# Latent attention: who scales the keys and weights the rotary part of the queries

## The chip, the cores and the metric

The kernel runs on one core of a Trainium2 chip. The metric is the device time of one execution in microseconds (us); the time of a kernel is the median of several runs. Five engines with their own instruction queues share the work: PE (TensorE, matrix products and transposes), DVE (VectorE), ACT (ScalarE), POOL (GpSimd) and SP (SyncE, which here only starts transfers). Each engine executes its instructions in the order written, and semaphores tie the engines together.

## The reference

The program is a two-layer backbone: retention and convolution, then a mixture of experts, then latent attention, then a second mixture of experts. Only the latent attention is touched. For each of 8 heads it computes queries and keys from low-rank latents, normalises each over its 192 columns, applies a weight per column, and rotates the last 64 columns by the position:

```python
def mla_project(h, w_in, q_a_g, kv_a_g, w_uq, w_ukv, qk_g_q, qk_g_k, pos):
    ...
    q = to_heads(rms_norm(c_q, q_a_g) @ w_uq, MLA_HEADS)
    kv = to_heads(rms_norm(c_kv, kv_a_g) @ w_ukv, MLA_HEADS)
    k_nope, v = kv[..., :MLA_NOPE], kv[..., MLA_NOPE:]
    ...
    k = jnp.concatenate([k_nope, k_pe], axis=-1)
    q = rms_norm(q, qk_g_q)
    k = rms_norm(k, qk_g_k)
    if pos is not None:
        q = jnp.concatenate([q[..., :MLA_NOPE], axial_rope(q[..., MLA_NOPE:], row, col)], axis=-1)
        k = jnp.concatenate([k[..., :MLA_NOPE], axial_rope(k[..., MLA_NOPE:], row, col)], axis=-1)
```

Sizes: 1024 latent tokens (8 query tiles of 128 rows) and 1280 keys (10 key tiles: latent and context), 128 plain and 64 rotary columns, all in float32. Softmax and the product with the values follow.

## The kernel before

Queries and keys are made in **steps**, one for each head and tile: 8 query steps and 10 key steps per head, 144 in all, numbered in the list `hd.steps`. A step s passes through the engines like this:

- PE, `place(s)` (L2527): transposes the finished rows of step s-2 (`la_taken`, two transposes, L2534) and multiplies out the raw rows of step s (L2543 for a query, L2549 for a key) into the same PSUM bank. Before it does so it waits until the rows of step s-2 are finished (semaphore `chain`) and until the bank is free.
- DVE, `take(s)` (L2837): copies the bank to one of three buffers `la_taken`. So one copy brings the raw rows of step s and the transposed rows of step s-2.
- ACT, `place(s)`: rounds the transposed rows to the high half (`la_kh`, `la_qh`, L2698; for a key also the values `la_vh`, L2696), then squares and sums the raw rows of step s (L2704).
- DVE, `low(s)` (L2847 and L2849 for a key, L2852 and L2854 for a query): the low halves of the rows of step s-2, after ACT's high halves.
- POOL, `step(s)`: finishes the raw rows of step s after ACT's sum. For a key: mean (L2996), norm weights times the rows (L2998), root (L3000, a power of -0.5), the rows times the root (L3003), the rotary part, made once for all heads in `la_kbase`, times the root, written twice (L3004). For a query: mean (L3008), root (L3011, kept in `hrq` and used by ACT later as the scale of the softmax), norm weights on the rotary part (L3013), rotation (L2964, L2966 twice, L2972).

The steps of the first head (`first`, `tail`) run among the projections of the latents. Those of heads 1 to 7 run one in a **slot** beside the attention of the head before: in each slot PE turns a tile of probabilities (L2572), then runs `place` of one step, then some pieces of scores (L2559), then the products with the values (L2583). In the same slot DVE runs, in this order: in 2 slots of 5 the row maximum of a block of scores (L2867, L2871); in others the reciprocal of a row sum (L2878); the low half of the turned probabilities (L2862); `take`; `low`. A head has 20 slots and 18 steps. Until the first head's steps are through, steps take turns between two PSUM banks; afterwards there is one bank, so PE's `place(s)` also waits for `take(s-1)`.

Of the kernel before, what the change touches and what calls it, by code (L numbers as in the profile page):

```python
# [2253 lines left out]
class Heads:  # L2254
# [13 lines left out]
    def __init__(self):  # L2268
        self.steps = [(kind, 0, t) for t in self.ORDER for kind in "kq" if kind == "k" or t < XT]
        for h in range(1, AH):  # L2270
            self.steps += [("q", h, t) for t in range(XT)] + [("k", h, t) for t in range(NT)]
        self.chained, n = [], 0
        for kind, _, _ in self.steps:
            n += 5 if kind == "k" else 7
            self.chained.append(n)

        at = {step[:1] + step[2:]: s for s, step in enumerate(self.steps) if step[1] == 0}
        self.first = [(at.get(("q", self.ORDER[p - 2])) if p >= 2 else None,
                       at.get(("k", self.ORDER[p - 1])) if 1 <= p <= NT else None) for p in range(NT + 2)]
        self.tail = [self.OF_HEAD + n for n in range(self.LAG)]  # L2280
        self.beside, self.up, self.pieces, self.maxed, self.scaled = {}, {}, {}, {}, {}
        for h in range(1, AH):
            for i in range(self.OF_HEAD):
                self.beside[2 * KEYT * (h - 1) - self.AHEAD + i] = self.OF_HEAD * h + self.LAG + i
            if h + 1 < AH:
                self.up[2 * KEYT * h - self.AHEAD - 1] = h + 1
        for i in range(AH * XT // 2):
            a, at = 2 * i, 5 * i - self.AHEAD
            for n, pieces in enumerate(([(a, 0)], [(a, 1)], [(a, 2), (a + 1, 0)], [(a + 1, 1)], [(a + 1, 2)])):
                self.pieces[at + n] = pieces  # L2290
            for m, done in ((a, at + 2), (a + 1, at + 4)):
                self.maxed[done + 1], self.scaled[done + 2] = m, m
# [13 lines left out]

    def make(self, s):
        return s if s < len(self.steps) else None

    def last(self, kind, h):  # L2310

# [3 lines left out]
def latent_attention(nc, io, g):  # L2315
# [4 lines left out]
    with ExitStack() as st:  # L2320
# [3 lines left out]
        def ringed(name, shape, first):  # L2324
# [43 lines left out]
        taken = tile("taken", [P, 3, 640])  # L2368
        gq, gk = tile("gq", [P, QKD]), tile("gk", [P, QKD])
        pe_in = [tile(f"pe_in{b}", [P, ROPE]) for b in range(2)]  # L2370
        kpg, qpg, ta, tb = (tile(n, [P, ROPE]) for n in ("kpg", "qpg", "ta", "tb"))
        ssq, ms, rstd = ([tile(f"{n}{b}", [P, 1]) for b in range(2)] for n in ("ssq", "ms", "rstd"))
        lss, lms, lrs = (tile(n, [P, 2]) for n in ("lss", "lms", "lrs"))
        pss, pse = tile("pss", [P, NT]), tile("pse", [P, NT])
# [13 lines left out]
        based = sem("based")  # L2388
        uq_in = sem.pair("uq_in")
        ukv_in, kvh_set, kvl_set = sem("ukv_in"), sem("kvh_set"), sem("kvl_set")  # L2390
        made, out_set, sq_set, chain, hi_set, lo_set = (sem(n) for n in (
            "made", "out_set", "sq_set", "chain", "hi_set", "lo_set"))
        scored, max_raw, max_set, exp_set, inv_set, normed = (sem(n) for n in (
            "scored", "max_raw", "max_set", "exp_set", "inv_set", "normed"))
        turned, ph_set, pl_set, summed, o_set = (sem(n) for n in ("turned", "ph_set", "pl_set", "summed", "o_set"))
# [38 lines left out]
        with nc.Block() as block:  # L2434
# [61 lines left out]
            def _(pe):  # L2496
# [29 lines left out]
                def place(s):  # L2526
                    before = s - 1 if bank(s) == bank(s - 1) else s - 2  # L2527
                    if before >= 0:
                        pe.wait_ge(out_set, before + 1)
                    turn, make = hd.turn(s), hd.make(s)  # L2530
                    if turn is not None:
                        pe.wait_ge(chain, hd.chained[turn])
                        for m, c0 in enumerate((first_col(turn), 512)):
                            last = nc.tensor.transpose(g.psum[:, bank(s), 256 + m * P:256 + (m + 1) * P],  # L2534
                                                       taken[:, turn % 3, c0:c0 + P], g.ident[:, :])
                    if make is not None:
                        kind, h, t = hd.steps[make]
# [13 lines left out]
                    last.then_inc(made, 1)  # L2551
# [234 lines left out]
            def _(dve):  # L2786
# [41 lines left out]
                def take(s):  # L2828

                    turn, make = hd.turn(s), hd.make(s)  # L2830
                    dve.wait_ge(made, s + 1)
                    if s >= 3:
                        dve.wait_ge(hi_set, s - 2)
                        if hd.steps[s - 3][0] == "k":
                            dve.wait_ge(lo_set, s - 2)
                    c = slice(256 if make is None else first_col(make), 256 if turn is None else 512)
                    nc.vector.tensor_copy(taken[:, s % 3, c], g.psum[:, bank(s), c]).then_inc(out_set, 1)  # L2837

                def low(s):
                    turn = hd.turn(s)  # L2840
# [58 lines left out]
                for p in range(NT + 2):  # L2899
                    if 1 <= p <= NT:  # L2900
                        latent_norm(p - 1)
                    if 1 <= p < NT - 1:
                        low_h(p + 1)
                    if 1 <= p < NT - 2:
                        scale(p + 2)
                    if 1 <= p <= NT:
                        low_c(p - 1)
                    if p == 0:
                        low_up(0)
                    for s in hd.first[p]:  # L2910
                        if s is not None:
                            take(s)
                            low(s)
                low_up(1)
                for s in hd.tail:
                    take(s)
                    low(s)

                for slot in hd.SLOTS:
                    if slot in hd.maxed:  # L2920
# [6 lines left out]
                    if slot in hd.beside:  # L2927
                        take(hd.beside[slot])
                        low(hd.beside[slot])
                    if slot in hd.up:  # L2930
                        low_up(hd.up[slot])

            @block.gpsimd
            def _(pool):
# [51 lines left out]
                def step(make):  # L2986
# [2 lines left out]
                    kind, h, t = hd.steps[make]  # L2989
                    b = make % 3  # L2990
                    n = hd.chained[make - 1] if make else 0
                    keys, pe, twice = taken[:, b, 0:NOPE], taken[:, b, 192:256], taken[:, b, 512:640]
                    pool.wait_ge(sq_set, make + 1)
                    settle(pool, g)
                    if kind == "k":
                        nc.gpsimd.tensor_scalar(hm[:, b:b + 1], ss[:, b:b + 1], pse[:, t:t + 1], 1.0 / QKD,  # L2996
                                                ALU.add, ALU.mult).then_inc(chain, 1)
                        nc.gpsimd.tensor_tensor(keys, keys, gq[:, 0:NOPE], ALU.mult).then_inc(chain, 1)  # L2998
                        pool.wait_ge(chain, n + 1)
                        nc.gpsimd.tensor_tensor(hr[:, b:b + 1], hm[:, b:b + 1], g.mhalf[:, 0:1], ALU.pow).then_inc(chain, 1)  # L3000
                        pool.wait_ge(chain, n + 3)
                        settle(pool, g)
                        nc.gpsimd.tensor_scalar(keys, keys, hr[:, b:b + 1], None, ALU.mult).then_inc(chain, 1)  # L3003
                        nc.gpsimd.tensor_scalar(twice.rearrange("p (c n) -> p c n", c=2),  # L3004
                                                kbase[:, t, :].unsqueeze(1).to_broadcast([P, 2, ROPE]), hr[:, b:b + 1], None,
                                                ALU.mult).then_inc(chain, 1)
                    else:
                        nc.gpsimd.tensor_scalar(hm[:, b:b + 1], ss[:, b:b + 1], 1.0 / QKD, EPS,  # L3008
                                                ALU.mult, ALU.add).then_inc(chain, 1)
                        pool.wait_ge(chain, n + 1)  # L3010
                        nc.gpsimd.tensor_tensor(hrq[h % 2][:, t:t + 1], hm[:, b:b + 1], g.mhalf[:, 0:1],  # L3011
                                                ALU.pow).then_inc(chain, 1)
                        nc.gpsimd.tensor_tensor(qpg[:, :], pe, gq[:, NOPE:], ALU.mult).then_inc(chain, 1)  # L3013
                        pool.wait_ge(chain, n + 3)
                        rope(chain, n + 3, twice, qpg[:, :], t)

                root(0)
                root(1)
# [174 lines left out]
```

## Time and profile before

| what | value |
|---|---|
| median of 3 runs | 3061.05 us (3060.86 to 3065.16) |
| profiled execution, its own time | 3058.62 us |
| its span, first to last instruction | 3056.8 us |
| mean granted TensorE clock (share of full speed) | 0.966 |
| steps of the attention, first to last transposition of `la_taken` | 1657.0 to 2248.0 us of the span |

The 1.8 us between the span and the profiled execution's own time lie around the program. Times in rows are microseconds from the start of the span. "idle 0.53 <-POOL ..." in brackets means that the engine stood still for 0.53 us ahead of this instruction, and what ended that.

### The profile page before, as it was taken

To read this page: it belongs to the slowest core of one execution; us is meant where nothing else is said; L and a number is where in the kernel's file an instruction comes from. 1 tells how busy PE (TensorE), PEld (TensorE's weight loads), DVE (VectorE), ACT (ScalarE), POOL (GpSimd) and SP (SyncE) were. 2 spreads that over 40 slices of the span, in tenths; PEclk is the share of its full clock that TensorE was granted. 3 is DMA by queue.
4 is the path that set the end of the run, shared out by engine and by line. 5 is a ranking of instruction groups with operands and counts; after the bars stand their busy time and mean duration, and the time that the engine had idled before them with its cause. 6 is when DMAs were issued, how large, how long until landed. Compare 5 with 4: busy or idle time off the path is not lost. (4 is left out here: it accounts for less than half of the span.)

```text
span 3056.8 us, 47849 instructions
## 1 busy us (share of the span) xinstructions
PE 2830.2 (93%) x16950; PEld 2259.5 (74%) x16950; DVE 2123.8 (69%) x2557; ACT 1569.5 (51%) x2232; POOL 734.9 (24%) x1256
## 2 busy tenths in 40 slices
PE   7999997689599999999987989999998949999998
PEld 4767886678277777777767878888887738888887
DVE  4577945745677677776755457777765589999997
ACT  3212214533155555555544456676674237777775
POOL 1000003800011121221205765665620001111111
PEclk9999998889699999999998999999999979999999
DMA  6366315444787787887862000000012489999995
GB/s 243 131 213 209 124 55 220 138 145 159 319 346 289 293 296 291 293 304 293 307 213 81 18 10 25 17 18 19 8 67 104 145 322 386 396 389 398 396 395 188
DMA packets 129983, 631.45 MB, mean 207 GB/s; under 512 B 15057, under 2 KB 29521, under 8 KB 71090
## 3 DMA queue, kind: packets, MB, share of 16 engines
q1 hardware_dynamic: 117554, 591.87, 50.5%
q0 software_dynamic: 12288, 37.75, 4.9%
q8 instruction: 81, 1.33, 0.2%
q14 instruction: 60, 0.49, 0.0%
HBM read 563.41 MB, written 66.16 MB: 206 GB/s over the span
## 5 line engine op out<-in xcount | busy, mean ns | idle before, releaser
L2172 DVE TENSOR_TENSOR ex_wlo<-ring,ex_whi 128x2048 fp32r<-128x2048 f32 x384 | 877.7, 2290 | 228.5 <-ACT ex_whi L2101 223.2
L2101 ACT CAST ex_whi<-ring 128x2048 fp32r<-128x2048 f32 x384 | 727.6, 1904 | 260.7 <-PE psum L2066 207.8
L2066 PE MATMUL psum<-ex_whi,ex_xh 128*128 128x512 f32 x1024 | 403.8, 394 | 4.5 <-DVE ex_xl L2186 4.5
L2066 PE MATMUL psum<-ex_whi,ex_xl 128*128 128x512 f32 x1024 | 399.4, 390 | 0.0
L2066 PE MATMUL psum<-ex_wlo,ex_xh 128*128 128x512 f32 x1024 | 398.7, 389 | 0.0
L2066 PEld LDWEIGHTS psum<-ex_whi,ex_xh 128*128 128x128 f32 x1024 | 192.3, 188 | 49.9 <-issue 11.5
L481 PE MATMUL psum<-fr_whi,fr_hh 128*128 128x512 f32 x560 | 222.0, 398 | 5.4 <-DVE fr_hl L666 2.5
L2066 PEld LDWEIGHTS psum<-ex_whi,ex_xl 128*128 128x128 f32 x1024 | 192.2, 188 | 40.8
L2066 PEld LDWEIGHTS psum<-ex_wlo,ex_xh 128*128 128x128 f32 x1024 | 192.4, 188 | 38.5
L481 PE MATMUL psum<-fr_wlo,fr_hh 128*128 128x512 f32 x560 | 217.4, 390 | 0.7 <-DVE fr_wlo L672 0.7
L481 PE MATMUL psum<-fr_whi,fr_hl 128*128 128x512 f32 x560 | 217.4, 390 | 0.0
L2066 PE MATMUL psum<-ex_whi,ex_hh 128*128 128x512 f32 x512 | 209.4, 409 | 0.0
L2066 PE MATMUL psum<-ex_whi,ex_hl 128*128 128x512 f32 x512 | 200.7, 392 | 0.0
L2066 PE MATMUL psum<-ex_wlo,ex_hh 128*128 128x512 f32 x512 | 199.9, 390 | 0.0
L727 DVE SCALAR_TENSOR_TENSOR conv_y<-conv_u,fr_taps,conv_y 128x1295 f32<-128x1295 f32 x120 | 179.9, 1563 | 0.0
L1969 POOL DMA_INDIRECT x_d<-ex_yc,idx_s x16 | 25.7, 1604 | 606.0 <-DVE ex_yc L2214 606.0
L1969 POOL DMA_INDIRECT out_x<-ring,idx_x x16 | 52.3, 3270 | 478.3 <-DVE ring L2207 478.3
L2559 PE MATMUL psum<-la_kh,la_qh 128*128 128x512 f32 (+1 forms) x384 | 146.9, 386 | 0.2
L2862 DVE TENSOR_TENSOR la_pTl<-psum,la_pTh 128x512 fp32r<-128x512 f32 x160 | 110.2, 689 | 48.2 <-ACT la_pTh L2711 43.6
L2559 PE MATMUL psum<-la_kl,la_qh 128*128 128x512 f32 (+1 forms) x384 | 137.1, 357 | 0.0
L2837 DVE COPY la_taken<-psum 128x448 f32<-128x448 f32 (+2 forms) x146 | 94.6, 648 | 47.1 <-PE psum L2549 28.7
L481 PEld LDWEIGHTS psum<-fr_whi,fr_hh 128*128 128x128 f32 x560 | 105.0, 188 | 26.5 <-DVE fr_hl L666 2.7
(327 smaller groups left out, 6031.6 us busy)
## 6 DMA issues: line engine op xcount, KB each, us to landing
ring<-in_moe_w SPq DMA_DIRECT2D x384, 1024.0 KB, 8.6
fr_raw<-in_mod_w SPq DMA_DIRECT2D x24, 1024.0 KB, 5.1
rec_d<-fr_work SPq DMA_DIRECT2D x72, 256.0 KB, 2.6
rest_w<-in_mod_w SPq DMA_DIRECT2D x16, 1024.0 KB, 20.2
fr_raw<-in_ev_w_in SPq DMA_DIRECT2D x14, 1024.0 KB, 6.0
ring<-rec_d SPq DMA_DIRECT2D x10, 1024.0 KB, 15.9
h_d<-ring SPq DMA_DIRECT2D x18, 512.0 KB, 3.0
fr_arena<-in_mod_w SPq DMA_DIRECT2D x8, 1024.0 KB, 12.0
```

The lines of the kernel that those rows point to most:

```text
L481: last = nc.tensor.matmul(g.psum[:, bank(s), :], pairs[n][0][t][:, 4 * b + k, :], pairs[n][1][m % 3][:, k, :], start=(b == 0 and i == 0), ...
L727: nc.vector.scalar_tensor_tensor(conv.y[:, j, :], us, w, conv.y[:, j, :], ALU.mult, ALU.add).then_inc(conv_set[j], 1)
L1969: pool.indirect_dma_start(dst, bass.IndirectOffsetOnAxis(ap=idx[:, e:e + 1], axis=0), src[:, :], None, compute_op=ALU.add).then_inc(done, 16)
L2066: last = nc.tensor.matmul(g.psum[:, 2 + i % 2, :], x[:, 4 * b + k, :], w[n][:, k, :], start=(b == 0 and k == 0 and first == 0), stop=(b == ...
L2101: nc.scalar.copy(whi[m % RING][:, :, :], slot(i)[:, 4 * b:4 * b + 4, :]).then_inc(hi_set, 1)
L2172: nc.vector.tensor_tensor(wlo[n][:, :, :], slot(i)[:, 4 * b:4 * b + 4, :], whi[n][:, :, :].bitcast(F32), ALU.subtract).then_inc(lo_set, 1)
L2559: last = nc.tensor.matmul(score_bank(n, c), q, k[s][:, m, k0:k1], start=(i == 0), stop=(i == len(products) - 1))
L2837: nc.vector.tensor_copy(taken[:, s % 3, c], g.psum[:, bank(s), c]).then_inc(out_set, 1)
L2862: nc.vector.tensor_tensor(pTl[tile % 2][:, :], g.psum[:, turn_bank(tile), :], pTh[tile % 2][:, :].bitcast(F32), ALU.subtract).then_inc(pl_ ...
```

## The change

For a key step, POOL keeps only the mean and the root. The rows times weights and root become one instruction on DVE, and the rotary part times the root a second one; both stand in a new function `scale_keys`, called for step s-1 right after `take(s)` and `low(s)`. PE waits for a new semaphore `k_scaled` ahead of the transposition of a key. For a query step, DVE multiplies the 64 rotary columns by their weights as it takes them from PSUM; POOL rotates first and does mean and root afterwards, and from the second head on PE waits for the rotation alone.

```diff
         for kind, _, _ in self.steps:
-            n += 5 if kind == "k" else 7
+            n += 2 if kind == "k" else 6
...
                     if turn is not None:
-                        pe.wait_ge(chain, hd.chained[turn])
+                        kind, h, t = hd.steps[turn]
+                        if kind == "k":
+                            pe.wait_ge(k_scaled, hd.keys(turn))
+                        else:
+                            pe.wait_ge(chain, hd.chained[turn] - (2 if h else 0))
...
                     c = slice(256 if make is None else first_col(make), 256 if turn is None else 512)
+                    if make is not None and hd.steps[make][0] == "q":
+                        nc.vector.tensor_tensor(taken[:, s % 3, 512:512 + ROPE], g.psum[:, bank(s), 192:256],
+                                                gq[:, NOPE:], ALU.mult)
                     nc.vector.tensor_copy(taken[:, s % 3, c], g.psum[:, bank(s), c]).then_inc(out_set, 1)
+
+                def scale_keys(s):
+                    if s < 0 or s >= len(hd.steps) or hd.steps[s][0] != "k":
+                        return
+                    t, b = hd.steps[s][2], s % 3
+                    keys, twice = taken[:, b, 0:NOPE], taken[:, b, 512:640]
+                    dve.wait_ge(chain, hd.chained[s])
+                    nc.vector.scalar_tensor_tensor(keys, keys, hr[:, b:b + 1], gq[:, 0:NOPE], ALU.mult, ALU.mult)
+                    nc.vector.tensor_scalar(twice.rearrange("p (c n) -> p c n", c=2),
+                                            kbase[:, t, :].unsqueeze(1).to_broadcast([P, 2, ROPE]), hr[:, b:b + 1], None,
+                                            ALU.mult).then_inc(k_scaled, 1)
...
                         take(hd.beside[slot])
                         low(hd.beside[slot])
+                        scale_keys(hd.beside[slot] - 1)
...
                     if kind == "k":
...
-                        nc.gpsimd.tensor_tensor(keys, keys, gq[:, 0:NOPE], ALU.mult).then_inc(chain, 1)
...
-                        nc.gpsimd.tensor_scalar(keys, keys, hr[:, b:b + 1], None, ALU.mult).then_inc(chain, 1)
-                        nc.gpsimd.tensor_scalar(twice.rearrange("p (c n) -> p c n", c=2),
-                                                kbase[:, t, :].unsqueeze(1).to_broadcast([P, 2, ROPE]), hr[:, b:b + 1], None,
-                                                ALU.mult).then_inc(chain, 1)
                     else:
+                        rope(chain, n, twice, twice[:, 0:ROPE], t)
...
-                        nc.gpsimd.tensor_tensor(qpg[:, :], pe, gq[:, NOPE:], ALU.mult).then_inc(chain, 1)
-                        pool.wait_ge(chain, n + 3)
-                        rope(chain, n + 3, twice, qpg[:, :], t)
```

How the instructions stand on DVE in one slot with a key step, and the start of the next, in the middle of a head. Names are those of the list above; lines of the changed kernel are other lines (L2884 is the low half of the probabilities, L2848 the copy of `take`, L2869 and L2871 the two of `low`, L2856 and L2857 those of `scale_keys`, L2889 the row maximum). Before:

```order
L2862 TENSOR_TENSOR la_pTl_9528<-psum,la_pTh_9526 128x512
L2837 COPY la_taken<-psum 128x512
L2847 TENSOR_TENSOR la_vl_9517<-la_taken,la_vh_9515 128x128
L2849 TENSOR_TENSOR la_kl_9513<-la_taken,la_kh_9511 128x2x128
L2867 TENSOR_REDUCE ring<-psum 128x1
```

Now:

```order
L2884 TENSOR_TENSOR la_pTl_9528<-psum,la_pTh_9526 128x512
L2848 COPY la_taken<-psum 128x512
L2869 TENSOR_TENSOR la_vl_9517<-la_taken,la_vh_9515 128x128
L2871 TENSOR_TENSOR la_kl_9513<-la_taken,la_kh_9511 128x2x128
L2856 SCALAR_TENSOR_TENSOR la_taken<-la_taken,ring,la_gq 128x128
L2857 TENSOR_SCALAR la_taken<-la_kbase,ring 128x128
L2889 TENSOR_REDUCE ring<-psum 128x1
```

The two new instructions come last in the slot, behind the low half `la_kl`, and they finish the key of the step before.

On POOL, a key step followed by a query step. Before:

```order
L2996 TENSOR_SCALAR ring<-ring,la_pse 128x1
L2998 TENSOR_TENSOR la_taken<-la_taken,la_gq 128x128
L3000 TENSOR_TENSOR ring<-ring,mhalf 128x1
L3003 TENSOR_SCALAR la_taken<-la_taken,ring 128x128
L3004 TENSOR_SCALAR la_taken<-la_kbase,ring 128x128
L3008 TENSOR_SCALAR ring<-ring 128x1
L3011 TENSOR_TENSOR ring<-ring,mhalf 128x1
L3013 TENSOR_TENSOR la_qpg<-la_taken,la_gq 128x64
L2964 TENSOR_TENSOR la_ta<-la_qpg,la_cs 128x64
L2966 TENSOR_TENSOR la_tb<-la_qpg,la_cs 128x2x16 x2
L2972 TENSOR_TENSOR la_taken<-la_ta,la_tb 128x128
```

Now (L3021 and L3024 are mean and root of the key, L2989 to L2997 the rotation, L3027 and L3030 mean and root of the query):

```order
L3021 TENSOR_SCALAR ring<-ring,la_pse 128x1
L3024 TENSOR_TENSOR ring<-ring,mhalf 128x1
L2989 TENSOR_TENSOR la_ta<-la_taken,la_cs 128x64
L2991 TENSOR_TENSOR la_tb<-la_taken,la_cs 128x2x16 x2
L2997 TENSOR_TENSOR la_taken<-la_ta,la_tb 128x128
L3027 TENSOR_SCALAR ring<-ring 128x1
L3030 TENSOR_TENSOR ring<-ring,mhalf 128x1
```

Three of five instructions of a key step and one of seven of a query step have left POOL, and the rotation stands ahead of the root.

## Rows read from the trace of the kernel before

**Rows 1.** The page's first part: busy time of each engine over the span.

```profile
PE 2830.2 (93%) x16950; PEld 2259.5 (74%) x16950; DVE 2123.8 (69%) x2557; ACT 1569.5 (51%) x2232; POOL 734.9 (24%) x1256
```

**Rows 2.** Waits from 1600 to 2300 us: who for whom, total, times, longest.

```profile
PE psum L2534 <- POOL la_taken L3004: 18.1, 25, 4.3
PE psum L2534 <- POOL la_taken L2972: 9.5, 6, 3.0
DVE la_vl L2847 <- ACT la_kh L2698: 61.6, 80, 1.5
```

**Rows 3.** Busy time by stretch: one head's key steps, and a stretch of head 1.

```profile
core 0: us, PE busy (x) PEld busy (x) DVE busy (x) ACT busy (x) POOL busy (x), PEclk, DMA share, GB/s
1934.00:1967.00 33.00, 31.82 (x200) 27.30 (x199) 24.22 (x50) 24.63 (x59) 22.63 (x48) 1.00 0.03 9
1780.00:1800.00 20.00, 15.35 (x85) 12.90 (x84) 11.43 (x25) 11.95 (x30) 13.25 (x35) 0.91 0.01 2
```

**Rows 4.** Groups of instructions on POOL: count, busy us, mean ns, idle before.

```profile
L3003 POOL TENSOR_SCALAR la_taken<-la_taken,ring 128x128 f32<-128x128 f32 x80 | 49.1, 613 | 16.8 <-POOL ring L3000 16.8
L3004 POOL TENSOR_SCALAR la_taken<-la_kbase,ring 128x128 f32<-128x128 f32 x80 | 48.5, 606 | 0.0
L2998 POOL TENSOR_TENSOR la_taken<-la_taken,la_gq 128x128 f32<-128x128 f32 x80 | 36.5, 456 | 0.0
L3011 POOL TENSOR_TENSOR ring<-ring,mhalf 128x1 f32<-128x1 f32 x64 | 35.4, 553 | 5.3
L3013 POOL TENSOR_TENSOR la_qpg<-la_taken,la_gq 128x64 f32<-128x64 f32 x64 | 20.6, 322 | 0.0
```

**Rows 5.** Timeline, one key slot without row maximum: start, duration, instruction, idle ahead.

```profile
1948.13 0.42 DVE L2849 TENSOR_TENSOR la_kl<-la_taken,la_kh 128x256 fp32r<-128x256 f32 x1
...
1948.43 0.41 PE L2534 MATMUL psum<-ident,la_taken 128*128 128x128 f32 x2 [0.53 <-POOL la_taken L3004]
...
1949.60 0.69 DVE L2837 COPY la_taken<-psum 128x512 f32<-128x512 f32 x1 [0.20 <-PE psum L2549]
...
1950.96 0.29 DVE L2847 TENSOR_TENSOR la_vl<-la_taken,la_vh 128x128 fp32r<-128x128 f32 x1 [0.67 <-ACT la_kh L2698]
...
1951.17 0.42 DVE L2849 TENSOR_TENSOR la_kl<-la_taken,la_kh 128x256 fp32r<-128x256 f32 x1
```

**Rows 6.** Timeline, the next slot, with a row maximum.

```profile
1951.50 1.49 DVE L2867 TENSOR_REDUCE ring<-psum 128x1 f32<-128x1280 f32 x1
...
1955.52 0.42 DVE L2849 TENSOR_TENSOR la_kl<-la_taken,la_kh 128x256 fp32r<-128x256 f32 x1
```

**Rows 7.** Timeline, the two ends of the ten key steps of one head (head 3).

```profile
1933.90 0.29 DVE L2854 TENSOR_TENSOR la_qh<-la_taken,la_qh 64x128 fp32r<-64x128 f32 x1
...
1934.84 0.38 PE L2534 MATMUL psum<-ident,la_taken 128*128 128x128 f32 x2
...
1938.24 0.42 DVE L2849 TENSOR_TENSOR la_kl<-la_taken,la_kh 128x256 fp32r<-128x256 f32 x1
...
1966.12 0.41 PE L2534 MATMUL psum<-ident,la_taken 128*128 128x128 f32 x2
...
1967.87 0.62 DVE L2837 COPY la_taken<-psum 128x448 f32<-128x448 f32 x1 [0.43 <-PE psum L2543]
```

**Rows 8.** The nearest DVE instructions in size and kind: min/median/max ns, or mean.

```profile
L2815 DVE SCALAR_TENSOR_TENSOR la_early<-la_early,la_lrs x10: 477/480/539, 1633.2 to 1747.6; 128x256 f32<-128x256 f32 x10
L2893 DVE TENSOR_SCALAR la_gq<-la_gq 128x192 f32<-128x192 f32 x1 | 0.3, 252 | 0.0
L2852 DVE TENSOR_TENSOR la_ql<-la_taken,la_qh x64: 291/293/544, 1669.7 to 2215.3; 128x128 fp32r<-128x128 f32 x64
```

**Rows 9.** Timeline of PE among the first head's last steps, at the lower clock.

```profile
1752.50 0.63 PE L2534 MATMUL psum<-ident,la_taken 128*128 128x128 f32 x2
...
1753.97 0.28 PE L2549 MATMUL psum<-la_ukvh,la_ckl 128*128 128x256 f32 x1
...
1757.29 0.64 PE L2534 MATMUL psum<-ident,la_taken 128*128 128x128 f32 x2 [3.04 <-POOL la_taken L2972]
```

More of the change, by code:

```diff
@@ L2308, in make, with keys @@
         return s if s < len(self.steps) else None
+    def keys(self, s):
+        return sum(1 for kind, _, _ in self.steps[:s + 1] if kind == "k")
     def last(self, kind, h):
@@ L2370, in latent_attention @@
         pe_in = [tile(f"pe_in{b}", [P, ROPE]) for b in range(2)]
-        kpg, qpg, ta, tb = (tile(n, [P, ROPE]) for n in ("kpg", "qpg", "ta", "tb"))
+        kpg, ta, tb = (tile(n, [P, ROPE]) for n in ("kpg", "ta", "tb"))
         ssq, ms, rstd = ([tile(f"{n}{b}", [P, 1]) for b in range(2)] for n in ("ssq", "ms", "rstd"))
@@ L2390, in latent_attention @@
         ukv_in, kvh_set, kvl_set = sem("ukv_in"), sem("kvh_set"), sem("kvl_set")
-        made, out_set, sq_set, chain, hi_set, lo_set = (sem(n) for n in (
-            "made", "out_set", "sq_set", "chain", "hi_set", "lo_set"))
+        made, out_set, sq_set, chain, k_scaled, hi_set, lo_set = (sem(n) for n in (
+            "made", "out_set", "sq_set", "chain", "k_scaled", "hi_set", "lo_set"))
         scored, max_raw, max_set, exp_set, inv_set, normed = (sem(n) for n in (
@@ L2913, in _ @@
                             low(s)
+                            scale_keys(s - 1)
                 low_up(1)
@@ L2917, in _ @@
                     low(s)
+                    scale_keys(s - 1)
                 for slot in hd.SLOTS:
@@ L2991, in step @@
                     n = hd.chained[make - 1] if make else 0
-                    keys, pe, twice = taken[:, b, 0:NOPE], taken[:, b, 192:256], taken[:, b, 512:640]
+                    twice = taken[:, b, 512:640]
                     pool.wait_ge(sq_set, make + 1)
@@ L2997, in step @@
                                                 ALU.add, ALU.mult).then_inc(chain, 1)
-                        nc.gpsimd.tensor_tensor(keys, keys, gq[:, 0:NOPE], ALU.mult).then_inc(chain, 1)
                         pool.wait_ge(chain, n + 1)
                         nc.gpsimd.tensor_tensor(hr[:, b:b + 1], hm[:, b:b + 1], g.mhalf[:, 0:1], ALU.pow).then_inc(chain, 1)
-                        pool.wait_ge(chain, n + 3)
-                        settle(pool, g)
-                        nc.gpsimd.tensor_scalar(keys, keys, hr[:, b:b + 1], None, ALU.mult).then_inc(chain, 1)
-                        nc.gpsimd.tensor_scalar(twice.rearrange("p (c n) -> p c n", c=2),
-                                                kbase[:, t, :].unsqueeze(1).to_broadcast([P, 2, ROPE]), hr[:, b:b + 1], None,
-                                                ALU.mult).then_inc(chain, 1)
                     else:
+                        rope(chain, n, twice, twice[:, 0:ROPE], t)
                         nc.gpsimd.tensor_scalar(hm[:, b:b + 1], ss[:, b:b + 1], 1.0 / QKD, EPS,
                                                 ALU.mult, ALU.add).then_inc(chain, 1)
-                        pool.wait_ge(chain, n + 1)
+                        pool.wait_ge(chain, n + 5)
                         nc.gpsimd.tensor_tensor(hrq[h % 2][:, t:t + 1], hm[:, b:b + 1], g.mhalf[:, 0:1],
                                                 ALU.pow).then_inc(chain, 1)
-                        nc.gpsimd.tensor_tensor(qpg[:, :], pe, gq[:, NOPE:], ALU.mult).then_inc(chain, 1)
-                        pool.wait_ge(chain, n + 3)
-                        rope(chain, n + 3, twice, qpg[:, :], t)
                 root(0)
```

## Prediction

> **What bounds the kernel now.** I read the page's busy times first. PE is busy for 93% of the span, DVE for 69%, POOL for 24% [rows 1]. That makes PE the engine whose stalls cost time, and it says nothing yet about the attention, which is some 590 us of the span (1657.0 to 2248.0). So next I read the waits of that stretch. PE waits for POOL in only two lines: 18.1 us in all for finished keys and 9.5 us for rotated queries [rows 2]. These 27.6 us are the most that taking work from POOL can give back to PE. The third row is the one to remember: in every one of the 80 key steps DVE stands still for ACT's high half of the keys, 61.6 us in all [rows 2]. DVE runs its instructions in order, so what stands behind that wait waits too.
>
> The stretches come third. In the ten key steps of head 3 PE is busy for 31.82 of 33 us and DVE for 24.22 [rows 3]. Ten of DVE's waits for ACT (0.67 us in one slot [rows 5], 61.6/80 = 0.77 us on average [rows 2]) are 7.7 us of its 8.8 us of idle time. So DVE has about 1 us to spare in ten steps, although it looks 27% idle.
>
> The timeline shows the order inside a slot [rows 5]. PE's transposition of a finished key starts at 1948.43, released by POOL. DVE takes the bank 1.17 us later, at 1949.60. Its low half of the keys ends at 1951.17 + 0.42 = 1951.59, 1.99 us after the take began. In the slot before, the low half ended at 1948.55 (1948.13 + 0.42), 0.12 us after PE had already started. So today PE's next step is ahead of the end of DVE's slot, and it can be, since it waits for POOL's work of the slot before and not for DVE's tail.
>
> **What leaves POOL.** A key step loses 456 + 613 + 606 ns [rows 4] and the 0.21 us that POOL waits for its own root (16.8 us over 80 [rows 4]), 1.9 us in all. A query step loses 322 ns, and from the second head on PE no longer waits for the root, 553 ns, and the mean beside it [rows 4]: about 1 us of latency. Off PE's path this is worth nothing; on it, at most 27.6 us. Of that, the query part counts. The 9.5 us are six waits, the longest 3.04 us [rows 9]; with 1 us taken off each, some 4 us come back. The first head's steps still wait for root and mean, and single-bank steps now carry the multiplication in `take`, so I take 3 us. The key part of 18.1 us isn't gained but replaced, as follows.
>
> **What DVE gets, and its price.** Two instructions per key step. The trace has no 128-column form of the first. With 256 columns it takes 480 ns; a plain product of two operands of 128 columns takes 293 ns [rows 8]. Between these I take 0.35 us, nearer the shorter because the width is the same. For the second, 192 columns with a constant take 252 ns [rows 8]; a per-row scalar will add a little, so 0.28 us. Neighbouring rows overlap by some 0.05 us, so together 0.60 us; bounds 0.45 us (both at their lower rows, overlapping) and 0.75 us (480 + 252).
>
> The query's multiplication of 64 columns lies between the 252 and the 293 ns of [rows 8], say 0.25 us. In a query slot DVE waits for PE (0.43 us [rows 7]), and this hides it. Without that cover, 56 steps of heads 1 to 7 would cost 14 us.
>
> By the Trainium skill ("VectorE: DVE Perf Modes", section on the fixed extra latency per instruction), a float32 two-operand instruction takes (N + 151)/0.96 ns, whatever its width a fixed part of 0.16 us. The 293 ns of [rows 8] agree (291 by the formula). By it alone the two would be about 0.5 us (291 + 224), and the sum below some 7 us smaller.
>
> **Where it lands: a new cycle through PE and DVE.** The scaling of key s-1 stands behind `take(s)` and `low(s)`, and `place(s+1)` on PE waits for it. `take(s+1)` in turn waits for `place(s+1)`. That closes a loop once per slot, where POOL's chain had a slot more. Behind PE's waiting transposition are queued the scores and the value products, and DVE, ACT and POOL wait for these. One turn of the loop without a row maximum: scaling to transposition 0.1 us, transposition to take 1.17, take to the end of the low half 1.99 [rows 5], scaling 0.6: 3.86 us. The reciprocal and the low half of the probabilities fit inside the 1.27 us in which DVE waits for PE.
>
> With a row maximum DVE itself sets the pace. From the end of one low half to the next, 1951.59 to 1955.94, are 4.35 us today [rows 5, 6], and 4.95 with the scaling.
>
> Now ten key steps, from [rows 7]. The low half of the last query step before them ends at 1934.19; plus 0.6 and 0.1, the first key can be transposed at 1934.89, against 1934.84 today: nothing lost. Then come one slot with a row maximum of 4.47 us today (1934.19 to 1938.66), 5.07 then; three of 4.95; four of 3.86; and a last slot in which PE makes a query. There, transposition to take is 1967.87 - 1966.12 = 1.75 instead of 1.17 [rows 7], less 0.07 for the shorter copy of 448 columns: 4.37. Sum: 5.07 + 14.85 + 15.44 + 4.37 = 39.73. The tenth key's scaling ends at 1934.79 + 39.73 = 1974.52 and PE transposes at 1974.62, against 1966.12 today [rows 7]. That is **8.5 us lost per head**. Each 0.1 us of the price moves it by 1.0.
>
> Afterwards the loop is open. DVE then stands to PE as it does today, so the loss is not caught up in the query steps, where PE is the bound. The ten key steps recur for heads 1 to 7: 7 x 8.5 = 59.5 us. The first head's key steps lie among long projections and mostly have more room; I leave them at nothing.
>
> **The clock.** At 1780 to 1800 PE was busy for 15.35 of 20 us (77%) and the granted clock was 0.91 [rows 3]. The new key stretches would be busy for 31.8 of 41.5 us, also 77%. A mean of 0.91 is 18% of the time at 1.2 instead of 2.4 GHz. At the lower level the transposition and the six products take 1752.50 to 1754.25, 1.75 us [rows 9], 0.58 more than 1.17. Of the 5 slots per head that PE's part bounds, 18% make 7 x 5 x 0.18 x 0.58 = 3.7 us. I take 2 us, halfway to none.
>
> **Sum.** -3 + 59.5 + 2 = +58.5 us on the profiled execution's 3058.62: 3117.1. The median of the runs shown lies 2.4 us above that execution, so 3119.5, **3119 us**. With the price at its bounds (7 x 1.5 = 10.5 us): 3108 to 3130.
>
> **Rivals.**
>
> *Only DVE's load counts.* If PE's part of the loop hid under other work, DVE would need 10 x 0.6 = 6 us more per head and has about 1 us to spare: 5 us, times 7 = 35, less 3: 3093 us. For it speaks that DVE orders other work between scaling and take; against it, that this work (0.85 us) is shorter than 1.27 us [rows 5].
>
> *The clock falls further.* PE with regular holes at half speed for half the time: 7 x 5 x 0.5 x 0.58 = 10 us for the loop, and the same again where slots now bound by DVE come to be bound by PE: about 3140 us. For it speaks 0.91 at the same busy share [rows 3]; against it, that the holes would be short, about 1 us each.
>
> *Faster: POOL was the limit, and DVE is in time.* All 27.6 us come back: 3061 - 27 = 3034 us. It decides at one point: DVE must have scaled the key before PE arrives. The low half would have to end 0.7 us before the transposition; in [rows 5] it ends 0.12 us after it. Only in the first key slot of [rows 7] (1934.19 to 1934.84) is there about that much room.
>
> There is a rule that speaks for this side. Today the longest of 64 small DVE instructions is 544 ns against a median of 293 [rows 8], so something holds DVE up now and then. The Trainium skill ("SBUF — State Buffer", section "SBUF: two separate sides") says that a DVE instruction with two SBUF operands and a GpSimd instruction exclude each other for the whole instruction. With 240 instructions fewer on POOL the scaling and the low halves would be held less; since the median lies 2 ns above the minimum [rows 8], few are held now, and I give it no term.
>
> *No change.* The scaling on DVE ends when POOL's does today, since POOL released PE in [rows 5] too. That needs a price of almost nothing.
>
> **How the numbers follow.** 3108 to 3130: 0.55. Load alone, 3080 to 3108: 0.20. Lower clock, 3130 to 3150: 0.13. Faster: 0.07. Within 0.2% (about what a measurement of this kernel can tell from no change): 0.05. Slower by over 0.2%: 0.55 + 0.20 + 0.13 = 0.88. The range 3086 to 3138 leaves out the faster and the same case and the tails of the two neighbours.
>
> **What would show it.** In the profile after: PE's transposition in key steps waits for DVE, 0.5 to 1.5 us each, in most of 70 steps; the waits for POOL's keys are gone. The distance from the first to the last transposition of ten keys grows from 31.3 us (1934.84 to 1966.12 [rows 7]) to about 39.7. The two new instructions last 0.60 us together. The granted clock in these stretches is below 1.00. I am wrong if the scaling runs ahead of PE's arrival, if PE finds other work in that time, or if the new instructions cost well under 0.45 us.

## The result and the profile after

The changed kernel takes **3114.53 us** (median of four runs, 3110.89 to 3118.92), the kernel before, measured with it, 3062.16 us (four runs, 3060.86 to 3065.16). The ratio is 1.0168, with a 95% interval of 1.0151 to 1.0184: slower by 52.4 us. 3119 us were predicted, with a range of 3086 to 3138.

The first part of the page of after shows little that would announce this. VectorE (DVE) has 224 instructions more than in [rows 1], GpSimd (POOL) 304 fewer:

```profile
PE 2838.1 (91%) x16950; PEld 2262.4 (73%) x16950; DVE 2166.7 (70%) x2781; ACT 1573.0 (50%) x2232; POOL 589.1 (19%) x952
```

DVE gains 43 us of work, POOL loses 146. PE is busy for 8 us more with the same instructions, so most of the time lost is PE standing idle. The waits from 1600 to 2350 us say before what (who for whom: total us, times, longest us):

```profile
PE psum L2542 <- DVE la_taken L2857: 70.7, 60, 3.2
...
PE psum L2542 <- POOL la_taken L2997: 3.0, 3, 1.5
...
DVE la_vl L2869 <- ACT la_kh L2706: 60.9, 80, 1.5
```

They answer to [rows 2]. PE's 18.1 us of waiting for POOL's keys are gone, and PE waits 70.7 us for the second of DVE's two new instructions (L2857). The rotated queries cost 3.0 us instead of 9.5. DVE's hole in front of its low half is as large as before: 60.9 us against 61.6. New work was put on DVE, and DVE's idle time in the key steps was not used for it.

PE's timeline over the ten key steps of head 3 shows the wait step by step (start, duration, instruction, idle time ahead and what ended it); the other transpositions and PE's other work are left out:

```profile
1955.36 0.41 PE L2542 MATMUL psum<-ident,la_taken 128*128 128x128 f32 x2
...
1963.96 0.41 PE L2542 MATMUL psum<-ident,la_taken 128*128 128x128 f32 x2 [0.93 <-DVE la_taken L2857]
...
1968.79 0.41 PE L2542 MATMUL psum<-ident,la_taken 128*128 128x128 f32 x2 [1.42 <-DVE la_taken L2857]
...
1972.57 0.41 PE L2542 MATMUL psum<-ident,la_taken 128*128 128x128 f32 x2 [0.37 <-DVE la_taken L2857]
...
1994.27 0.41 PE L2542 MATMUL psum<-ident,la_taken 128*128 128x128 f32 x2 [0.48 <-DVE la_taken L2857]
```

From the first to the last are 38.91 us, against 31.28 in [rows 7]. Eight of the nine transpositions behind the first wait for DVE, 0.37 to 1.42 us each. DVE's timeline over one turn of the loop shows what it does meanwhile:

```profile
1968.08 0.35 DVE L2856 SCALAR_TENSOR_TENSOR la_taken<-la_taken,ring,la_gq 128x128 f32<-128x128 f32 x1
1968.35 0.29 DVE L2857 TENSOR_SCALAR la_taken<-la_kbase,ring 128x128 f32<-128x128 f32 x1
1968.56 0.15 DVE L2900 RECIPROCAL ring<-ring 128x1 f32<-128x1 f32 x1
...
1969.95 0.69 DVE L2848 COPY la_taken<-psum 128x512 f32<-128x512 f32 x1 [0.65 <-PE psum L2557]
1971.31 0.29 DVE L2869 TENSOR_TENSOR la_vl<-la_taken,la_vh 128x128 fp32r<-128x128 f32 x1 [0.67 <-ACT la_kh L2706]
1971.52 0.42 DVE L2871 TENSOR_TENSOR la_kl<-la_taken,la_kh 128x256 fp32r<-128x256 f32 x1
1971.86 0.35 DVE L2856 SCALAR_TENSOR_TENSOR la_taken<-la_taken,ring,la_gq 128x128 f32<-128x128 f32 x1
```

Read it as a circle: the scaling ends at 1968.64, PE transposes at 1968.79, DVE's take starts at 1969.95 (having waited 0.65 us for PE), the low half ends at 1971.94 (having waited 0.67 us for ACT), and the next scaling starts. Three engines wait for each other in turn, and the pitch of 3.78 us (1968.08 to 1971.86) has no slack in it.

**Where the 52.4 us lie.** The attention, from its first to its last transposition, took 590.85 us before (1657.01 to 2247.86) and 642.61 after (1662.70 to 2305.31): 51.8 us more. The ten key steps of heads 2 to 6 take 7.6 us more each (38 in all), those of head 7 6.2 (37.50 against 31.29), and those of head 1 8.9 (40.35 against 31.42). Head 1's query steps give back 1.2 and the first head 0.6. The span of the profiled execution grew by more, 59.1 us (3056.8 to 3115.9), because in this one execution after reached the attention 5.7 us later and took 1.6 us longer behind it, in code that is the same in both.

### The profile page after: what moved, and what is told of

It is laid out like the page before. It is cut to its first block and busy times, and to the rows that moved or that the text cites. A ratio compares the mean times of both kernels' runs of the same rounds, so it can differ in the third digit from the quotient of the medians.

```text
span 3115.9 us, 47683 instructions
## 1 busy us (share of the span) xinstructions
PE 2838.1 (91%) x16950; PEld 2262.4 (73%) x16950; DVE 2166.7 (70%) x2781; ACT 1573.0 (50%) x2232; POOL 589.1 (19%) x952
## 5 line engine op out<-in xcount | busy, mean ns | idle before, releaser
L2884 DVE TENSOR_TENSOR la_pTl<-psum,la_pTh 128x512 fp32r<-128x512 f32 x160 | 109.5, 685 | 44.2 <-ACT la_pTh L2719 41.9
L2719 ACT CAST la_pTh<-psum 128x512 fp32r<-128x512 f32 x160 | 93.4, 584 | 65.7 <-PE psum L2580 64.4
L2542 PE MATMUL psum<-ident,la_taken 128*128 128x128 f32 x288 | 58.5, 285 | 74.6 <-DVE la_taken L2857 70.7
```

Source lines behind the costliest of these rows:

```text
L2719: nc.scalar.copy(pTh[tile % 2][:, :], g.psum[:, turn_bank(tile), :]).then_inc(ph_set, 1)
L2884: nc.vector.tensor_tensor(pTl[tile % 2][:, :], g.psum[:, turn_bank(tile), :], pTh[tile % 2][:, :].bitcast(F32), ALU.subtract).then_inc(pl_ ...
```

## Experiments

Two theories were to be told apart. **The loop** (the prediction's): the scaling stands behind the low half on DVE, PE waits for it, and DVE's next take waits for PE. **The load:** 0.6 us more DVE work per key step costs the same wherever it stands. They disagree about the same two instructions in another place, and about the same load when nobody waits for it. "Before" in the comparisons of the first four is 3061.28 us (19 runs).

**1. The scaling in the hole.** DVE waits for ACT between take and low half. The scaling goes there, and nothing else changes (the same in all three places that call it):

```diff
                         take(hd.beside[slot])
-                        low(hd.beside[slot])
                         scale_keys(hd.beside[slot] - 1)
+                        low(hd.beside[slot])
```

> The changed kernel with one difference: the two scaling instructions stand between the take and the low halves, in the 0.67 to 0.88 us in which VectorE waits for ScalarE, and no longer behind the low halves. Theory A (a loop through TensorE and VectorE: the scaling at the slot's end releases TensorE's next step): the loop opens, a key can be transposed 1.17 + 0.68 + 0.6 = 2.45 us after the one before, less than a slot of 3.1 us; the distance from the first to the last transposition of a head's ten keys falls from 38.9 us to 31 us or a little under, and the time to between 3050 and 3062 us. Rival B (VectorE's added load costs the time, wherever it stands): the distance stays above 35 us and the time above 3090 us.

Measured: 3056.05 us (ten runs), ratio to before 0.9983 (0.9973 to 0.9993). Key steps take 31.6 us per head instead of 38.9, a little more than the 31 expected: in three slots of ten PE still waits 0.45 to 0.49 us for the scaling. DVE still does all that the change gives it, and the kernel is some 57 us faster than after (by the two ratios, 1.0168 and 0.9983, of 3061). DVE's timeline:

```profile
1938.15 0.68 DVE L2848 COPY la_taken<-psum 128x512 f32<-128x512 f32 x1
1938.74 0.34 DVE L2856 SCALAR_TENSOR_TENSOR la_taken<-la_taken,ring,la_gq 128x128 f32<-128x128 f32 x1
1939.00 0.28 DVE L2857 TENSOR_SCALAR la_taken<-la_kbase,ring 128x128 f32<-128x128 f32 x1
1939.70 0.29 DVE L2869 TENSOR_TENSOR la_vl<-la_taken,la_vh 128x128 fp32r<-128x128 f32 x1 [0.42 <-ACT la_kh L2706]
```

The two instructions now fill the hole, and 0.42 us of it are still left over. PE's and DVE's waits over the attention (1640 to 2330 us):

```profile
DVE la_vl L2869 <- ACT la_kh L2706: 31.6, 78, 1.0
...
PE psum L2542 <- DVE la_taken L2857: 20.3, 27, 3.2
```

DVE's wait for ACT has halved (61.6 to 31.6 us): 30 us of idle time became work. The load theory falls: it allowed for no such difference between two places. The 5 us by which this kernel beats before lie in the first two heads: from the first transposition to head 1's first key are 130.6 us instead of 136.8. There the granted clock was higher too, 0.97 in the first head and 1.00 in head 1's queries against 0.93 in both before. How much of the gain is shorter waiting and how much the clock was not separated.

**2. The scaling in front of take.** It is then ready a take and a low half earlier than in after, but stands where DVE has no hole:

```diff
+                        scale_keys(hd.beside[slot] - 1)
                         take(hd.beside[slot])
                         low(hd.beside[slot])
-                        scale_keys(hd.beside[slot] - 1)
```

> The changed kernel with the scaling ahead of the take, where it fills no wait for ScalarE but releases TensorE early. Theory A: the loop is open too, but in slots with a row maximum VectorE's own time grows by 0.6 us; with about 1 us to spare per head the distance over ten keys is 31.3 + 9 x 0.58 - 1 = 35.5 us, and the time 3062 - 3 + 7 x 4.2 = 3088 us; slower than the version with the scaling in the gap by 25 us or more. Rival B: as in the version with the scaling in the gap, within 5 us of it.

Measured: 3077.95 us (four runs), ratio 1.0054 (1.0037 to 1.0071), 34.4 us per head. DVE's timeline and PE's wait:

```profile
1945.94 0.35 DVE L2856 SCALAR_TENSOR_TENSOR la_taken<-la_taken,ring,la_gq 128x128 f32<-128x128 f32 x1
1946.21 0.28 DVE L2857 TENSOR_SCALAR la_taken<-la_kbase,ring 128x128 f32<-128x128 f32 x1
1946.40 0.68 DVE L2848 COPY la_taken<-psum 128x512 f32<-128x512 f32 x1
```

```profile
PE psum L2542 <- DVE la_taken L2848: 19.2, 40, 1.9
```

PE no longer waits for the scaling, except once. It waits for the take that stands behind it. The loop theory had 35.5 us per head and 3088 us: 4.2 us more than before where 3.1 were measured. The order of the three places (in the hole, before take, at the end) is as it said; the distance to the kernel with the scaling in the hole is 22 us, where 25 or more were expected.

**3. Only the query part.** The kernel before, with DVE multiplying the queries' norm weights and PE no longer waiting for the root from the second head on; keys stay on POOL:

```diff
-            n += 5 if kind == "k" else 7
+            n += 5 if kind == "k" else 6
...
-                        pe.wait_ge(chain, hd.chained[turn])
+                        kind, h, t = hd.steps[turn]
+                        pe.wait_ge(chain, hd.chained[turn] - (2 if kind == "q" and h else 0))
...
+                        nc.vector.tensor_tensor(taken[:, s % 3, 512:512 + ROPE], g.psum[:, bank(s), 192:256],
+                                                gq[:, NOPE:], ALU.mult)
```

> The kernel before with the query part of the change alone: weights of the rotary columns on VectorE, rotation ahead of the root, keys finished on GpSimd as before. My sum gives this part -3 us: 3056 to 3062 us. If the query part itself were slowed by the multiplication in the take (0.22 us in 56 steps on one bank), it would be slower by up to 12 us, 3074 us.

Measured: 3059.61 us (ten runs), ratio 0.9994 (0.9984 to 1.0003). That is no difference that can be told from none. PE's waits from 1640 to 2330 us show where the gain went:

```profile
PE psum L2535 <- POOL la_taken L3008: 18.5, 26, 4.3
PE psum L2535 <- POOL ring L3016: 5.1, 2, 3.2
PE psum L2535 <- POOL la_taken L2976: 1.3, 2, 0.8
```

The waits for rotated queries fell from the 9.5 us of [rows 2] to 1.3. But two steps of the first head now wait 5.1 us for the root, which POOL makes after the rotation. Of the 9.5 us 6.4 are still there, most of it at another instruction, and the attention is 0.9 us shorter (589.91 against 590.85).

**4. Only the load.** The kernel before, with two instructions of the same kinds and width on DVE behind the low half of each key step. Nobody waits for them; POOL still makes the keys:

```diff
+                def load_only(s):
+...
+                    nc.vector.scalar_tensor_tensor(gk[:, 0:NOPE], gq[:, 0:NOPE], gk[:, NOPE:NOPE + 1], gq[:, 0:NOPE],
+                                                   ALU.mult, ALU.mult).then_inc(loaded, 1)
+                    dve.wait_ge(loaded, n + 1)
+                    nc.vector.tensor_scalar(gk[:, 0:NOPE].rearrange("p (c n) -> p c n", c=2),
+                                            gq[:, NOPE:].unsqueeze(1).to_broadcast([P, 2, ROPE]), gk[:, NOPE:NOPE + 1],
+                                            None, ALU.mult).then_inc(loaded, 1)
...
                         low(hd.beside[slot])
+                        load_only(hd.beside[slot] - 1)
```

> The kernel before, in which VectorE runs two more instructions of the same size at the same place in each key step (behind the low halves), with results that nobody uses and nobody waits for; keys are finished on GpSimd as before. Theory A: this costs what VectorE's load is worth by itself, (9 x 0.62 - 1.2) x 7 = 31 us at most, the distance over ten keys at most 35.7 us against 38.9; the time lies between 3075 and 3093 us, 20 us or more below the changed kernel. Rival B: as the changed kernel without its query part, about 3115 us. Rival C (only the wait costs): 3062 us.

Measured: 3090.55 us (four runs), ratio 1.0095 (1.0078 to 1.0112), 35.2 us per head: 3.95 us of after's 7.6. The time lies in the range of theory A, 24 us below after; rival B, which had 3115, falls, and so does C, in which this load would have cost nothing. DVE's timeline shows that this load is the dearer one:

```profile
1944.54 0.35 DVE L2865 SCALAR_TENSOR_TENSOR la_gk<-la_gq,la_gk 128x128 f32<-128x128 f32 x1
1944.93 0.36 DVE L2868 TENSOR_SCALAR la_gk<-la_gq,la_gk 128x128 f32<-128x128 f32 x1
1945.21 1.48 DVE L2881 TENSOR_REDUCE ring<-psum 128x1 f32<-128x1280 f32 x1
```

Both write the same tile, so a wait stands between them. From the first one's start to the next instruction are 0.67 us, against 0.48 in after (1968.08 to 1968.56, where the reciprocal starts). So, if the two add up, the load at the end of the slot costs at most 3.95 us per head, and PE's wait for it at least the other 3.7.

**5. The first instruction alone on DVE, at the same place.** After, with the rotary part of the keys back on POOL, behind the root. This shortens the loop by the second instruction and leaves its order as it is:

```diff
-                    nc.vector.scalar_tensor_tensor(keys, keys, hr[:, b:b + 1], gq[:, 0:NOPE], ALU.mult, ALU.mult)
-                    nc.vector.tensor_scalar(twice.rearrange("p (c n) -> p c n", c=2),
-...
-                                            ALU.mult).then_inc(k_scaled, 1)
+                    nc.vector.scalar_tensor_tensor(keys, keys, hr[:, b:b + 1], gq[:, 0:NOPE], ALU.mult,
+                                                   ALU.mult).then_inc(k_scaled, 1)
...
+                        nc.gpsimd.tensor_scalar(twice.rearrange("p (c n) -> p c n", c=2),
+...
+                                                ALU.mult).then_inc(chain, 1)
```

> The changed kernel (scaling behind the low halves) with only the 128 plain columns of a key scaled on VectorE; the rotary part goes back to GpSimd, behind the root. VectorE's price per key step falls from 0.58 to about 0.35 us. Theory A (loop): every slot's turn of the loop shrinks by 0.23 us, the distance over ten keys from 38.9 to 38.9 - 9 x 0.23 = 36.8 us, and the time by 7 x 2.1 = 15 us to about 3099 us; GpSimd's 0.6 us are hidden. Rival D (the number of instructions or the wait itself costs, not their length): the time falls by less than 5 us.

Measured: 3098.76 us (four runs; before 3061.56, 17 runs), ratio 1.0119 (1.0105 to 1.0134), 36.64 us per head. The two instructions, by kind (minimum/median/maximum ns, first to last start):

```profile
L2857 DVE SCALAR_TENSOR_TENSOR la_taken<-la_taken,ring,la_gq x80: 346/353/435, 1659.7 to 2284.9; 128x128 f32<-128x128 f32 x80
...
L3026 POOL TENSOR_SCALAR la_taken<-la_kbase,ring x80: 609/612/662, 1659.9 to 2283.1; 128x128 f32<-128x128 f32 x80
```

The same rotary part takes 612 ns on POOL and 287 on DVE, and the kernel is some 15 us faster with it on POOL (1.0168 - 1.0119 of 3061). Rival D, which allowed for less than 5 us, falls. In the loop an instruction counts in every key step. Beside it these 612 ns cost next to nothing: PE waits for them once, 3.5 us ahead of the very first key, where it waited 3.2 us for DVE in after.

**6 and 7. Both ideas together, and the first head's roots.** Kernel 1 with the rotary part on POOL (the edit of 5), and then, in 7, the first head's queries too no longer wait for the root:

```diff
-                            pe.wait_ge(chain, hd.chained[turn] - (2 if h else 0))
+                            pe.wait_ge(chain, hd.chained[turn] - 2)
```

> The version with the scaling between take and low halves, with the rotary part of the keys back on GpSimd. In that version TensorE still waits 0.45 to 0.49 us for the scaling in three slots of ten, those behind a row maximum; each of these waits should shrink by about 0.23 us. Theory A: the distance over ten keys falls from 31.6 to about 30.9 us, the time by some 5 us against that version, to 3051 us. If VectorE's wait for ScalarE had hidden the scaling wholly, there would be no difference: 3056 us.

> The last one, and TensorE waits for the rotation alone in the first head's query steps too. TensorE waited for the first head's roots for 3.0 us in two places in the version with the scaling in the gap; what of this isn't replaced by the next wait comes back: 0 to 3 us, 3048 to 3051 us.

Measured: kernel 6 3055.08 us (ten runs), ratio 0.9972 (0.9962 to 0.9981); kernel 7 3051.89 us (seven runs), ratio **0.9969 (0.9957 to 0.9980)**. Key steps take 31.1 us per head in both, half a microsecond less than in kernel 1. Kernel 7 is faster than both kernels of this case, by some 10 us than before and some 61 than after (by the ratios). How 1, 6 and 7 stand to each other their intervals don't settle. In one execution of each the attention took 584.7, 581.8 and 580.2 us. PE's waits from 1640 to 2330 us, of 6 and then of 7:

```profile
PE psum L2543 <- POOL la_taken L3026: 6.7, 4, 3.5
...
PE psum L2543 <- POOL ring L3034: 3.5, 2, 1.8
...
PE psum L2543 <- DVE la_taken L2849: 2.5, 3, 1.2
```

```profile
PE psum L2543 <- POOL la_taken L3026: 6.7, 4, 3.5
...
PE psum L2543 <- DVE la_taken L2849: 4.3, 5, 1.2
```

The 3.5 us for roots are gone, and half of it returns as waits for the take.

## Why the prediction came out, point by point

**What bounds the kernel: right.** DVE's idle time was a wait inside an ordered queue, and work placed behind that wait could not use it. Kernel 1 shows it from the other side: placed inside, the same work costs 0.3 us in each of heads 2 to 6 (31.6 against 31.3) instead of 7.6.

**The loop: right in mechanism, 0.9 us per head too large.** Sum and measurement, slot by slot of head 3: 5.07 against 4.82 for the first; 4.95 against 4.83, 4.75 and 4.83 with a row maximum; 3.86 against 3.78 (three times) and 3.85 without; 4.37 against 4.49 for the last. Together 39.73 against 38.91. The first key transposition came without loss, as said.

The term that was mis-sized is the pair's 0.60 us. It explains the slots in the middle; that the first was 0.25 us shorter than said and the last 0.12 longer it does not explain alone. The two durations were right (0.35 and 0.28 taken):

```profile
L2856 DVE SCALAR_TENSOR_TENSOR la_taken<-la_taken,ring,la_gq x80: 343/352/431, 1662.0 to 2304.6; 128x128 f32<-128x128 f32 x80
L2857 DVE TENSOR_SCALAR la_taken<-la_kbase,ring x80: 273/287/290, 1662.3 to 2304.9; 128x128 f32<-128x128 f32 x80
```

But I made 0.60 of their 0.63, with one overlap of 0.05 us in mind. Two more instructions make two more joints, and in the timeline of after each instruction begins 0.08 us before the one ahead of it ends (1968.35 against 1968.43, 1968.56 against 1968.64). 0.64 - 0.16 = 0.48 us is what a slot with a row maximum grew by (4.83 against 4.35). This could have been read beforehand: in [rows 5] the second low half begins at 1951.17 and the first ends at 1951.25, the same 0.08 us. The Trainium skill ("VectorE: DVE Perf Modes", section "The DRAIN you can't avoid") has it that the next instruction, if nothing holds it, starts before the pipeline of the one ahead is empty. The trace of after agrees, with 0.08 us of overlap. In experiment 4, where a semaphore wait stands between the two, there is a gap of 0.04 us (1944.89 to 1944.93). The estimate by that page's formula (291 ns, and 224 with 64 for 128 columns) comes near 0.48 us by luck: both instructions last longer, 352 and 287 ns, and two overlaps take it back. The measurement decides.

That 0.1 us of the price moves a head by 1.0 us was nearly right. Experiment 5 shortened the way from the scaling's start to PE's transposition from 0.71 us (1968.08 to 1968.79) to 0.45 (1959.13 to 1959.58), and a head by 2.27 us: 0.9 for each 0.1.

**Seven equal heads: not quite.** Head 7 lost 6.2 us, not 7.6. Its last key step has no query step behind it, and the pitch there is 3.08 us (2302.23 to 2305.31) instead of 4.49. Head 1 lost 8.9: of the seven key stretches its alone ran at a lower clock.

**The clock: wrong.** I expected a granted clock below 1.00 in the key stretches and charged 2 us. Two stretches of after, head 3 and head 1 (columns as in [rows 3]):

```profile
1955.00:1995.00 40.00, 31.67 (x197) 26.75 (x195) 28.99 (x70) 25.16 (x59) 8.45 (x22) 1.00 0.02 7
1797.00:1838.00 41.00, 28.74 (x153) 23.60 (x154) 25.58 (x64) 21.81 (x53) 8.10 (x21) 0.88 0.00 1
```

In head 3 PE was busy for 79% of the time, close to the 77% expected, and the clock stayed at 1.00. The step that failed is to carry 0.91 over from a stretch of [rows 3] because its mean busy share was alike. In head 1 the clock was 0.88; there PE waited up to 2.5 us at a time. That stretch is 1.4 us longer than those of heads 2 to 6. Why one fell and the other did not was not tried.

**The query part: -3 us predicted, 0.9 found alone.** In experiment 3 the attention is 0.9 us shorter, and the median 1.7 us, which its interval doesn't tell from none. The step that failed is to take about 1 us off each of the six waits of [rows 2]. Two of them, 5.7 of the 9.5 us, are the first head's, and in experiment 3 PE still waits 5.1 us in the same steps, now for the root, which POOL makes behind the rotation. In after head 1's queries take 1.2 us less and the first head 0.6. The 1.2 us are not this part's gain. PE waits 3.8 us in that stretch in both kernels, but the clock differs (before, then after, columns as in [rows 3]):

```profile
1767.65:1793.84 26.19, 23.41 (x127) 20.08 (x127) 14.18 (x32) 13.18 (x34) 18.24 (x55) 0.93 0.00 1
1772.70:1797.68 24.98, 21.80 (x127) 18.71 (x127) 15.19 (x41) 12.98 (x34) 15.81 (x48) 1.00 0.01 2
```

The same 127 instructions kept PE busy for 23.4 us and for 21.8. So in head 1 the lower clock goes with 1.3 us more lost in the keys than in the other heads, and its absence with 1.2 us won in the queries: about nothing in sum, where 2 us were charged. The 0.25 us for the multiplication were near the truth (L2846, median 224 ns), and the query steps of heads 2 to 7 did not grow.

**The rivals.** Load alone: falls by experiments 1 and 4. Its size of 5 us per head was near what the load costs at that place (3.95 us for a dearer pair), so it described a part, not the whole. Clock: falls, as the key stretches of heads 2 to 7 all ran at 1.00. Faster: the point that decided it, whether DVE has scaled before PE arrives, is what kernel 1 changes, and kernel 1 is 5 us faster than before, not 27. The rule about shared SBUF access that spoke for this rival (the Trainium skill, "SBUF — State Buffer", section "SBUF: two separate sides") says that a DVE instruction with two SBUF inputs and a GpSimd instruction that reads SBUF exclude each other. The trace agrees. In before the six longest low halves of [rows 8] (533 and 544 ns) each began 0.07 us after POOL had begun the last product of a rotation, and ended 0.15 us behind its end:

```profile
1930.35 0.46 POOL L2972 TENSOR_TENSOR la_taken<-la_ta,la_tb 128x128 f32<-128x128 f32 x1
1930.41 0.54 DVE L2852 TENSOR_TENSOR la_ql<-la_taken,la_qh 128x128 fp32r<-128x128 f32 x1 [0.47 <-ACT la_qh L2698]
```

In after, with 304 instructions fewer on POOL (the prediction counted the keys' 240), none is held:

```profile
L2874 DVE TENSOR_TENSOR la_ql<-la_taken,la_qh x64: 291/292/294, 1675.0 to 2266.5; 128x128 fp32r<-128x128 f32 x64
```

In experiment 3, with only 64 fewer, the longest is 294 ns too: what counts is which two instructions meet. The median moved by 1 ns, so giving it no term was right.

In the attention 58.5 us were predicted and 51.8 found. Of the 6.7 between them heads 2 to 6 are 4.4, head 7 2.3 and the clock 2; against that stand 1.2 (the first head and head 1's queries gave back 1.8 and not 3) and 0.8 in head 1's keys and between the heads.

## What to carry to other kernels

Idle time of an in-order engine can be filled only by work that stands where the idle time is: find the wait that ends it, and ask on which side of that wait the new instruction will stand. Then ask who waits for the new instruction and whether the engine waits for that one in turn; if so, what it adds there counts once per turn of the loop, however idle both engines look, and a slower engine outside the loop can be the better place for it. A shorter chain on one engine is worth only the waits for it that the profile lists, less those that the new order makes.

## What the runs showed that was not expected

- PE's granted clock stayed at 1.00 through 40 us in which it was busy for 79%, with holes of up to 1.42 us in nearly every step.
- One kind of DVE instruction, a per-row scalar times 128 columns read as twice 64, took 287 ns (273 to 290) in after. In experiment 4, with other operands and POOL still making the keys, it took 366 ns (285 to 592):

```profile
L2868 DVE TENSOR_SCALAR la_gk<-la_gq,la_gk x80: 285/366/592, 1656.4 to 2279.1; 128x128 f32<-128x128 f32 x80
```

  The trace points to POOL's work and not to the operands. 17 of these 80 took 285 to 289 ns, with the same operands. The 63 others, 358 ns and more, all ran beside POOL's product of keys and weights (L3015), and each ended 0.08 to 0.09 us behind that product's end, as the second pair shows:

```profile
1906.83 0.57 POOL L3028 TENSOR_TENSOR ring<-ring,mhalf 128x1 f32<-128x1 f32 x1
1906.96 0.29 DVE L2868 TENSOR_SCALAR la_gk<-la_gq,la_gk 128x128 f32<-128x128 f32 x1
...
1944.61 0.60 POOL L3015 TENSOR_TENSOR la_taken<-la_taken,la_gq 128x128 f32<-128x128 f32 x1
1944.93 0.36 DVE L2868 TENSOR_SCALAR la_gk<-la_gq,la_gk 128x128 f32<-128x128 f32 x1
```

  In after POOL no longer makes that product. So this hold, about 0.08 us in most key steps, is one more reason why experiment 4's load was dearer than after's.
- The kernel before ranged from 3056.9 to 3066.7 us over the 19 runs of experiments 1 to 4, and from 3059.6 to 3072.0 over the 17 of the others. An effect of 1 or 2 us had to be read from distances inside the attention, and there a change of the granted clock can make as much.
